# Dependency tracking of the activation tiles by column halves, with both norms done half by half

## The edit

Each chunk of X, XN, HB and YB gets two dependency names, one for columns 0 to 383 and one for the rest, and so do RS and LNT. Squares, the pre-norm's scaling and the post-norm's pair of operations are looped block by block, all 8 chunks of the first block and then all 8 of the second; squares and pre-norm scalings, until now one instruction over all columns of a chunk, become two. All projections name the half that they read or write. The formula for the buffer TMP is unchanged: k is the block's number, so that all pairs of one block use the same TMP.

```diff
-    RX = [R("X%d" % i) for i in range(8)]
-    RXN = [R("XN%d" % i) for i in range(8)]
-    RHB = [R("HB%d" % i) for i in range(16)]
-    RY = [R("Y%d" % i) for i in range(8)]
+    class RB:
+        def __init__(self, name):
+            self.b = [R(name + "a"), R(name + "b")]
+
+        def cols(self, c0, c1):
+            out = []
+            if c0 < 384:
+                out.append(self.b[0])
+            if c1 > 384:
+                out.append(self.b[1])
+            return out
+
+        def all(self):
+            return list(self.b)
+
+    def flat(lst):
+        return [r for x in lst for r in x.all()]
+
+    RX = [RB("X%d" % i) for i in range(8)]
+    RXN = [RB("XN%d" % i) for i in range(8)]
+    RHB = [RB("HB%d" % i) for i in range(16)]
+    RY = [RB("Y%d" % i) for i in range(8)]
...
+    R_RSb = RB("RSb")
+    R_LNTb = RB("LNTb")
...
     def rms_stats(src_fn, rsrc, nt, nch, dsz):
-        for kc in range(nch):
-            act(XN[:, kc, 0:nt], src_fn(kc), AF.Square, [rsrc[kc]], [RXN[kc]])
+        for (b0, bn) in blocks(nt):
+            for kc in range(nch):
+                act(XN[:, kc, b0:b0 + bn], src_fn(kc)[:, b0:b0 + bn], AF.Square, rsrc[kc].cols(b0, b0 + bn),
+                    RXN[kc].cols(b0, b0 + bn))
         for (b0, bn) in blocks(nt):
             for kc in range(nch):
                 mm(PSN[:, 0:bn], ONES[:, :], XN[:, kc, b0:b0 + bn], kc == 0, kc == nch - 1,
-                   [RXN[kc], R_C], [R_PSN])
-            act(LNT[:, b0:b0 + bn], PSN[:, 0:bn], AF.Ln, [R_PSN], [R_LNT], bias=EPS, scale=1.0 / dsz)
-            act(RS[:, b0:b0 + bn], LNT[:, b0:b0 + bn], AF.Exp, [R_LNT], [R_RS], scale=-0.5)
+                   RXN[kc].cols(b0, b0 + bn) + [R_C], [R_PSN])
+            act(LNT[:, b0:b0 + bn], PSN[:, 0:bn], AF.Ln, [R_PSN], R_LNTb.cols(b0, b0 + bn), bias=EPS,
+                scale=1.0 / dsz)
+            act(RS[:, b0:b0 + bn], LNT[:, b0:b0 + bn], AF.Exp, R_LNTb.cols(b0, b0 + bn), R_RSb.cols(b0, b0 + bn),
+                scale=-0.5)
 
     def prenorm(l, i, nt):
-        rms_stats(lambda kc: X[:, kc, 0:nt], RX, nt, 8, D)
-        for kc in range(8):
-            c = nwi(l, i, kc)
-            stt(XN[:, kc, 0:nt], X[:, kc, 0:nt], NW[:, c:c + 1], RS[:, 0:nt], ALU.mult, ALU.mult,
-                [RX[kc], R_RS, R_C], [RXN[kc]])
+        rms_stats(lambda kc: X[:, kc, :], RX, nt, 8, D)
+        for (b0, bn) in blocks(nt):
+            for kc in range(8):
+                c = nwi(l, i, kc)
+                stt(XN[:, kc, b0:b0 + bn], X[:, kc, b0:b0 + bn], NW[:, c:c + 1], RS[:, b0:b0 + bn], ALU.mult, ALU.mult,
+                    RX[kc].cols(b0, b0 + bn) + R_RSb.cols(b0, b0 + bn) + [R_C], RXN[kc].cols(b0, b0 + bn))
 
     def postnorm_residual(l, i, nt, half):
-        rms_stats(lambda kc: YB[:, kc, 0:nt], RY, nt, 8, D)
+        rms_stats(lambda kc: YB[:, kc, :], RY, nt, 8, D)
         wt = NWH if half else NW
-        for kc in range(8):
-            c = nwi(l, i, kc)
-            for bi, (b0, bn) in enumerate(blocks(nt)):
+        for bi, (b0, bn) in enumerate(blocks(nt)):
+            for kc in range(8):
+                c = nwi(l, i, kc)
                 k = (kc * 2 + bi) % 2
                 stt(TMP[k][:, 0:bn], YB[:, kc, b0:b0 + bn], wt[:, c:c + 1], RS[:, b0:b0 + bn], ALU.mult, ALU.mult,
-                    [RY[kc], R_RS, R_C], [R_TMP[k]])
-                tt(X[:, kc, b0:b0 + bn], X[:, kc, b0:b0 + bn], TMP[k][:, 0:bn], ALU.add, [RX[kc], R_TMP[k]], [RX[kc]],
-                   eng=RES_ENG)
+                    RY[kc].cols(b0, b0 + bn) + R_RSb.cols(b0, b0 + bn) + [R_C], [R_TMP[k]])
+                tt(X[:, kc, b0:b0 + bn], X[:, kc, b0:b0 + bn], TMP[k][:, 0:bn], ALU.add,
+                   RX[kc].cols(b0, b0 + bn) + [R_TMP[k]], RX[kc].cols(b0, b0 + bn), eng=RES_ENG)
...
                         mm(pg[:, 0:bn], WS[si][:, kc, 0:128], XN[:, kc, b0:b0 + bn], kc == 0, kc == 7,
-                           [R_WS[si], RXN[kc]], [R_PSA[bi % 2]])
+                           [R_WS[si]] + RXN[kc].cols(b0, b0 + bn), [R_PSA[bi % 2]])
                     for kc in range(8):
                         mm(pu[:, 0:bn], WS[si][:, kc, 128:256], XN[:, kc, b0:b0 + bn], kc == 0, kc == 7,
-                           [R_WSu[si], RXN[kc]], [R_PSB[bi % 2]])
+                           [R_WSu[si]] + RXN[kc].cols(b0, b0 + bn), [R_PSB[bi % 2]])
                     act(SGT[bi % 2][:, 0:bn], pg[:, 0:bn], AF.Silu, [R_PSA[bi % 2]], [R_SGT[bi % 2]])
                     tt(HB[:, jj, b0:b0 + bn], SGT[bi % 2][:, 0:bn], pu[:, 0:bn], ALU.mult,
-                       [R_SGT[bi % 2], R_PSB[bi % 2]], [RHB[jj]])
+                       [R_SGT[bi % 2], R_PSB[bi % 2]], RHB[jj].cols(b0, b0 + bn))
...
-                           [R_WD[di], RHB[jj]], [R_PSC[k]])
+                           [R_WD[di]] + RHB[jj].cols(b0, b0 + bn), [R_PSC[k]])
                     if half == 0:
-                        cpy(YB[:, m, b0:b0 + bn], py[:, 0:bn], [R_PSC[k]], [RY[m]])
+                        cpy(YB[:, m, b0:b0 + bn], py[:, 0:bn], [R_PSC[k]], RY[m].cols(b0, b0 + bn))
                     else:
-                        tt(YB[:, m, b0:b0 + bn], py[:, 0:bn], YB[:, m, b0:b0 + bn], ALU.add, [R_PSC[k], RY[m]],
-                           [RY[m]])
+                        tt(YB[:, m, b0:b0 + bn], py[:, 0:bn], YB[:, m, b0:b0 + bn], ALU.add,
+                           [R_PSC[k]] + RY[m].cols(b0, b0 + bn), RY[m].cols(b0, b0 + bn))
```

More of the change, by code:

```diff
@@ L647, in proj_fm @@
                 mm(ps[:, 0:bn], WS[si][:, kc, coff:coff + 128], XN[:, kc, b0:b0 + bn], kc == 0, kc == 7,
-                   [R_WS[si], R_WSu[si], RXN[kc]], [rps])
+                   [R_WS[si], R_WSu[si]] + RXN[kc].cols(b0, b0 + bn), [rps])
             epi(ps, rps, b0, bn)
@@ L661, in proj_tm_tile @@
                 mm(ps[:, hf * 256:(hf + 1) * 256], XN[:, kc, ti * 128:(ti + 1) * 128], WS[si][:, kc, 0:256],
-                   kc == 0, kc == 7, [R_WS[si], R_WSu[si], RXN[kc]], [rps])
+                   kc == 0, kc == 7, [R_WS[si], R_WSu[si]] + RXN[kc].cols(ti * 128, ti * 128 + 128), [rps])
         cpy(VT2[hb][:, ti, :], ps[:, :], [rps], [R_VT2[hb][ti]])
@@ L678, in out_proj @@
                     mm(py[:, 0:bn], WD[di][:, kc, :], HB[:, kc, b0:b0 + bn], kc == 0, kc == nkc - 1,
-                       [R_WD[di], RHB[kc]], [R_PSC[k]])
-                cpy(YB[:, m, b0:b0 + bn], py[:, 0:bn], [R_PSC[k]], [RY[m]])
+                       [R_WD[di]] + RHB[kc].cols(b0, b0 + bn), [R_PSC[k]])
+                cpy(YB[:, m, b0:b0 + bn], py[:, 0:bn], [R_PSC[k]], RY[m].cols(b0, b0 + bn))
     def decay_tables(sigma, tiles, nt, rbt):
@@ L720, in f @@
             def f(ps, rps, b0, bn):
-                act(dst[:, b0:b0 + bn], ps[:, 0:bn], AF.Silu, [rps], [rdst])
+                act(dst[:, b0:b0 + bn], ps[:, 0:bn], AF.Silu, [rps],
+                    rdst.cols(b0, b0 + bn) if hasattr(rdst, "cols") else [rdst])
             return f
@@ L751, in mixer_even @@
                         mm(PSA[k][0:16, 0:bn], WS[si][:, kc, 0:16], XN[:, kc, b0:b0 + bn], kc == 0, kc == 7,
-                           [R_WS[si], R_WSu[si], RXN[kc]], [R_PSA[k]])
+                           [R_WS[si], R_WSu[si]] + RXN[kc].cols(b0, b0 + bn), [R_PSA[k]])
                     cpy(LR[0:16, b0:b0 + bn], PSA[k][0:16, 0:bn], [R_PSA[k]], [R_LR])
@@ L783, in mixer_even @@
                     proj_fm(si, 0, nt, epi_f)
-                    ts(LNT[:, 0:nt], FS[:, 1, 0:nt], -1.0, 1.0, ALU.mult, ALU.add, [R_FS[1]], [R_LNT])
+                    ts(LNT[:, 0:nt], FS[:, 1, 0:nt], -1.0, 1.0, ALU.mult, ALU.add, [R_FS[1]], R_LNTb.all())
                     sigma = 1.0
@@ L821, in mixer_even @@
                        [R_BS[4 + c]])
-                    tt(BS[:, c, 0:nt], LNT[:, 0:nt], FS[:, 2, 0:nt], ALU.mult, [R_LNT, R_FS[2]], [R_BS[c]])
-                    tt(KDB[:, c, 0:nt], LNT[:, 0:nt], FS[:, 3, 0:nt], ALU.mult, [R_LNT, R_FS[3]], [R_KDB[c]])
+                    tt(BS[:, c, 0:nt], LNT[:, 0:nt], FS[:, 2, 0:nt], ALU.mult, R_LNTb.all() + [R_FS[2]], [R_BS[c]])
+                    tt(KDB[:, c, 0:nt], LNT[:, 0:nt], FS[:, 3, 0:nt], ALU.mult, R_LNTb.all() + [R_FS[3]], [R_KDB[c]])
             if dbg < 6:
@@ L926, in stage_c @@
                 yo = mixer * 4
-                rh = [RHB[yo + i] for i in range(4)]
+                rh = [r for i in range(4) for r in RHB[yo + i].cols(ti * 128, ti * 128 + 128)]
                 tt(YALL[:, yo:yo + 4, cs], TMP[1][:, :].rearrange("p (a n) -> p a n", a=4), YALL[:, yo:yo + 4, cs],
@@ L1029, in epi_g @@
                     def epi_g(ps, rps, b0, bn, d=d):
-                        act(YALL[:, h * 4 + d, b0:b0 + bn], ps[:, 0:bn], AF.Silu, [rps], [RHB[h * 4 + d]])
+                        act(YALL[:, h * 4 + d, b0:b0 + bn], ps[:, 0:bn], AF.Silu, [rps],
+                            RHB[h * 4 + d].cols(b0, b0 + bn))
                     proj_fm(si, u * 128, nt, epi_g)
@@ L1131, in stage_c @@
                         ALU.mult, ALU.mult, [rosrc, R_RT, R_C], [R_TMP[1]])
-                rh = [RHB[h * 4 + i] for i in range(4)]
```

(5 more changed lines are left out.)

## What the kernel has to compute

```python
def rmsnorm(x, w):
    xf = x.astype(jnp.float32)
    y = xf * lax.rsqrt(jnp.mean(xf * xf, axis=-1, keepdims=True) + EPS)
    return (y * w.astype(jnp.float32)).astype(x.dtype)

def swiglu(x, w_gate, w_up, w_down):
    return (jax.nn.silu(x @ w_gate) * (x @ w_up)) @ w_down

for l in range(DEPTH):                      # in trunk
    x = x + 0.5 * rmsnorm(swiglu(rmsnorm(x, nw[0]), ...), nw[1])
    hn = rmsnorm(x, nw[2])
    m = even_mixer(hn, ...) if l % 2 == 0 else odd_mixer(hn, ...)
    x = x + rmsnorm(m, nw[3])
    x = x + 0.5 * rmsnorm(swiglu(rmsnorm(x, nw[4]), ...), nw[5])
```

## The kernel as it stood

| | before |
|---|---|
| median of 3 runs (lowest, highest) | 4846.96 us (4737.23, 5179.32) |
| the profiled execution: its time, its span | 4732.85 us, 4731.2 us |
| spans of the 8 cores | 4712.5 to 4731.2 us |
| granted TensorE clock, by core | 0.823 to 0.828 |
| busy: TensorE matmul, VectorE, ScalarE, GpSimd | 72%, 37%, 30%, 18% |
| chain that ended last: TensorE, VectorE, DMA, ScalarE | 59%, 18%, 8%, 7% |
| in 600 to 900 us: TensorE busy, DMA share | 273.88 of 300 us, 0.97 |

### Profiler output for the unedited kernel

One profiled execution on the slowest core, in us unless ns is written; L12 is line 12 of the kernel. 1 busy time (PEld: TensorE's weight loads), 2 busy tenths in 40 slices (PEclk: granted clock), 3 DMA queues, 4 the chain that ended last, 5 costly groups with the idle time before them and its releaser, 6 DMA issues.

```text
span 4731.2 us, 65618 instructions; the slowest of 8 cores (4712.5 to 4731.2 us)
## 1 busy us (share of the span) xinstructions
PE 3412.1 (72%) x21738; PEld 2094.1 (44%) x21738; DVE 1762.5 (37%) x3560; ACT 1401.9 (30%) x2670; POOL 828.6 (18%) x904
## 2 busy tenths in 40 slices
PE   6864697968696977479787769596435987655487
PEld 3533364535453544245445435373223654332155
DVE  1245413156422133631335631313553133444422
ACT  2234322234321224332223432224333222333221
POOL 3201132201121211023220103131001321000021
PEclk9977798989798988689898879797657988766588
DMA  9824497945498853269794539695336997677587
GB/s 128 81 34 44 43 102 69 104 52 68 57 85 116 83 55 43 36 64 102 68 89 61 70 43 96 100 115 56 60 63 98 121 87 80 156 179 178 173 83 88
DMA packets 1112855, 405.80 MB, mean 86 GB/s; under 512 B 934336, under 2 KB 1067344, under 8 KB 1112528
## 3 DMA queue, kind: packets, MB, share of 16 engines
q0 software_dynamic: 1031504, 286.49, 62.9%
q1 hardware_dynamic: 81024, 115.11, 7.7%
HBM read 632.51 MB, written 55.44 MB: 145 GB/s over the span
## 4 chain that ended last, share of the span: by engine, by line
PE 59%; DVE 18%; DMA 8%; ACT 7%; issue 6%; SPq 1%; DVEq 1%; ACTq 0%; POOLq 0%
PE PS L495 59%; DVE TMP L524 5%; DVE X L512 3%; DMA ret_s<-S0F 2%; DVE YB L512 2%; ACT YB L508 2%; DMA S0F<-sret 2%; DVE S0F L524 1%; DVE PT L512 1%; DVE XN L524 1%; DVE YB L777 1%; DMA X<-xT 1%; ACT XN L508 1%; ACT L508 1%; SPq L488 1%
## 5 line engine op out<-in xcount | busy, mean ns | idle before, releaser
L495 PE MATMUL PS<-XN,WS 128*128 128x384 bf16 (+1 forms) x10992 | 1836.8, 330 | 240.0 <-ACT YB L508 90.7
L495 PEld LDWEIGHTS PS<-XN,WS 128*128 128x128 bf16 x10992 | 1100.3, 101 | 940.5 <-issue 366.4
L495 PE MATMUL PS<-HB,WD 128*128 128x384 bf16 (+1 forms) x5376 | 844.7, 320 | 25.9 <-DVE HB L512 24.5
L512 DVE TENSOR_TENSOR HB<-SGT,PS 128x384 bf16<-128x384 f32 (+1 forms) x528 | 281.0, 532 | 1327.5 <-PE PS L495 1290.7
L495 PEld LDWEIGHTS PS<-HB,WD 128*128 128x128 bf16 x5376 | 529.4, 99 | 336.8 <-issue 41.8
L508 ACT ACTIVATE SGT<-PS 128x384 f32<-128x384 f32 (+1 forms) x528 | 248.5, 473 | 982.0 <-PE PS L495 980.2
L495 PE MATMUL PS<-XN,ONES 128*128 128x384 bf16 (+1 forms) x576 | 171.5, 411 | 436.2 <-ACT XN L508 392.4
L492 POOL DMA_DIRECT2D WS<-wg x264 | 231.5, 877 | 1402.5 <-PE PS L495 1399.1
L508 ACT ACTIVATE YB<-PS 128x384 f32<-128x384 f32 (+2 forms) x432 | 204.0, 472 | 486.3 <-PE PS L495 447.0
L495 PEld LDWEIGHTS PS<-XN,ONES 128*128 128x128 bf16 x576 | 62.0, 112 | 537.0 <-issue 523.1
L492 POOL DMA_DIRECT2D WD<-wd x192 | 203.3, 1060 | 473.0 <-PE PS L495 470.8
(11 more groups left out here) (107 smaller groups left out, 2632.1 us busy)
## 6 DMA issues: line engine op xcount, KB each, us to landing
WS<-wg POOLq DMA_DIRECT2D x264, 256.0 KB, 5.3
WS<-wu POOLq DMA_DIRECT2D x264, 256.0 KB, 6.3
WD<-wd POOLq DMA_DIRECT2D x192, 352.0 KB, 5.9
WS<-owin POOLq DMA_DIRECT2D x72, 512.0 KB, 6.3
S0F<-sret SPq DMA_DIRECT2D x64, 512.0 KB, 4.6
ret_s<-S0F SPq DMA_DIRECT2D x128, 256.0 KB, 3.9
WS<-ewin POOLq DMA_DIRECT2D x30, 512.0 KB, 5.7
WD<-owout POOLq DMA_DIRECT2D x24, 512.0 KB, 7.5
```

The lines of the kernel that those rows point to most:

```text
L495: return S.op("pe", lambda e, o=out, l=lhsT, r=rhs, a=start, b=stop: e.matmul(o, l, r, start=a, stop=b), reads, writes, cost=max(fsz(rhs), ...
L512: return S.op(eng, lambda e, o=out, a=in0, b=in1, p=op: e.tensor_tensor(out=o, in0=a, in1=b, op=p), reads, writes, cost=fsz(out) / 960.0 + ...
```

## Forecast, written ahead of the run

Where the change acts, a serial chain between two matmul stages was taken as the bound. 18 boundaries at 6 to 7 us (108 to 126 us) and perhaps 15 us from HB: 4733 - 125 = about 4610 us, between 4530 and 4710.

## On the chip

Change in run time: -2.4%.

| | before | after |
|---|---|---|
| median of 10 runs (lowest, highest) | 4798.31 us (4737.23, 5199.35) | 4626.9 us (4617.05, 4931.99) |
| ratio, 95% interval | | 0.9755 (0.9742 to 0.9767): faster |
| the profiled execution: its time, its span | 4732.85 us, 4731.2 us | 4623.49 us, 4622.0 us |
| granted TensorE clock, by core | 0.823 to 0.828 | 0.829 to 0.832 |

Both sets hold a few disturbed runs, which the ratio leaves out; it is therefore not the ratio of the medians. It stands for some 116 us; the two profiled executions differ by 109.4 us.

What follows compares the result with a forecast made beforehand.

Steps and rivals of the forecast that it cites:

- The first half's pairs start about 3.5 us sooner: Post-norm, each boundary: first half's statistics no longer wait for the second's, so its VectorE pairs start about 3.5 us sooner.
- VectorE does all 16 pairs first, and the statistics that run under them hide most of 6.3 us: Boundary: pre-norm statistics of the first half run under the post-norm pairs of the second, hiding most of 6.3 us.
- The count of 18: Number of boundaries between matmul stages, 144/8 = 18, by which the net gain of one boundary was multiplied.
- The shared TMP costs 2.7 us a boundary: Post-norm pairs: each scaling waits for the addition before it, about 0.17 us with lost overlap, 2.7 us a boundary.
- XN in pieces lets the last piece and the fenced mixers come some 6 us sooner: Pre-norm: XN written in pieces of about 0.55 us instead of 0.968, so last piece and fenced mixers come 6 us sooner.
- Down projections start on the first half of HB, the gated products, 15 us: Down projections: they may start on the first half of HB, perhaps 15 us in all.
- the 108 to 126 forecast: All boundaries: net gain of 6 to 7 us a boundary, 18 times, 108 to 126 us.
- The strongest case against: Boundary chain: new order hides no statistics; dependent pairs (18 times 2.7 us) and split squares' fixed cost give near 4800 us.
- late weights: TensorE: weights arriving too late for the earlier matmuls would only give the gain back; no size given.

## Looking back

### Why the prediction was right

The main cause: the pre-norm's statistics of the first column half are now formed while VectorE still finishes the post-norm of the second half. From the last addition into X to the first projection matmul the 15 boundaries where a post-norm leads straight into a pre-norm lost 148.7 - 58.7 = 90 us. With the pre-norm alone made whole-width again, the kernel took as long as before (ratio 1.0001, 0.9981 to 1.0022). The two names for the halves of RS, the norm's small statistics tile, carry much of it: with only those joined under one name, three quarters of the whole gain went (ratio 0.9936), 38 us of it from these 90 and another 38 because the post-norm's pairs started later.

The time forecast was 4610 us with a gain of 125; measured were 4626.9 us and 109 (between the traces) to 116 us (by the ratio). That the sum came so near is in part luck, since terms that failed were made up by others that it did not hold, as the last paragraphs of this section show. Step by step:

- *The first half's pairs start about 3.5 us sooner.* Right in kind, slightly large: from the last sum into YB to the first pair, (116.0 - 60.9)/18 = 3.1 us.
- *VectorE does all 16 pairs first, and the statistics that run under them hide most of 6.3 us.* Right: at the boundary in group 0 that the rows follow, the time from the end of the pairs to the first matmul fell from 7.8 to 0.8 us. The count of 18 was wrong: only 15 post-norms lead straight into a pre-norm; three end a token group, where X is stored and loaded anew.
- *The shared TMP costs 2.7 us a boundary.* Right: the 16 pairs took (382.5 - 332.8)/18 = 2.8 us more. With the buffer chosen by the chunk this went away and the kernel reached 0.9647 of before (0.9624 to 0.967), so the change as written leaves some 50 us lying.
- *XN in pieces lets the last piece and the fenced mixers come some 6 us sooner.* Right: at the hand-overs to mixers the time from the last addition to the first matmul fell from about 14.5 to 8.9 us. The feed-forward blocks gained too, by a way that I had not named. Before, chunk after chunk of XN fed both halves, so that the first four matmul groups (gate and up, of both halves) ended within half a microsecond, and TensorE waited for the first SiLU, whose table load had only begun. Now the first half's groups are done early and the load runs under the second half's matmuls.
- *Down projections start on the first half of HB, the gated products, 15 us.* Wrong, by all of it: this is the term of the sum that failed outright. TensorE's wait for HB did not move, as the waits below show; the six waits are those of the six output projections, where the fence behind a mixer holds TensorE until the last product is in HB. The 24 hand-overs to down projections had lost nothing before.

TensorE's waits for HB and SGT before the change (us in total, times, longest us):

```profile
PE PS L495 <- DVE HB L512: 24.5, 6, 4.8
...
PE PS L495 <- ACT SGT L508: 20.0, 12, 1.7
```

And the same waits after it:

```profile
PE PS L515 <- DVE HB L532: 24.4, 6, 4.8
...
PE PS L515 <- ACT SGT L528: 1.7, 5, 0.4
```

The wait for SGT, the SiLU's result, once in each of 12 feed-forward blocks, fell from 20.0 to 1.7 us, and the blocks, from first matmul to last sum, from 1999.7 to 1979.6 us in sum (median of the cores). With the pre-norm whole-width again the wait was back, 19.9 us in 12 times. So the 15 us missing for HB were made up here.

The whole balance, summed over a core (medians of the cores): the boundaries gave 95 us (55 and 90 less 50) instead of the 108 to 126 forecast, in part because only 15 of the 18 have a hand-over; HB gave nothing; the feed-forward blocks gave 20 us and the changes of token group 8 us, neither of which stood in the sum. The mixers took back 13 us: from their first matmul to the last sum into YB they took 2025 instead of 2011 us. That makes 110 us. The mixers' loss lies in the last three of the six. ScalarE's waits for the retention states that come by DMA grew from 222 to 238 us, which may be part of it; what lengthens the mixers was not tried.

The strongest case against, that the scheduler hides nothing and the dependent pairs lengthen the chain, did not come about: the pairs did lengthen, by 50 us (49 forecast), but the statistics were hidden. Nor did late weights give the gain back: on the slowest cores TensorE's waits for them were 30.6 us before and 34.1 us after.

### What to carry to other kernels

When one stage ends in a reduction that the next must wait for, split both along an axis that the reduction does not cross, down to the names of the small statistics tile: here a single shared name on RS undid three quarters of it. Price a reordered loop also for what rode on the old order; here a buffer index that alternated in one loop order stood still in the other and cost 50 us of the 90 that the overlap gained. And before counting a wait as something to win, look at how often it occurs: 6 waits in a kernel with 24 such hand-overs belong to another place.

### What the runs showed of the hardware

In the post-norm's pairs, a VectorE scaling that waits for the addition just before it starts 0.10 us after that one's end, and one that need not wait for it starts 0.09 us before: 0.19 us for a wait on the engine's own predecessor, as the timelines with the shared and the alternating TMP show. Over the kernel the pairs with the shared buffer took 49.8 us more. The Trainium skill, page "VectorE: DVE Perf Modes", section "The DRAIN you can't avoid", says of a chain of copies that the semaphore after each costs nothing extra; for these pairs, where the instruction waits for its direct predecessor, the measurement differs, and it decides.

Every table load of ScalarE took 1.28 us. At the start of a feed-forward block TensorE stood still for 1.6 to 1.7 us before the change, while the load and the first SiLU ran; after it, with the second half's matmuls at hand, for 0.4 us at most (on the slowest core of each). The same figure for the load itself, 1283 ns, stands in the Trainium skill, page "ScalarE: Activation LUTs", section "What ACT_TABLE_LOAD costs"; this trace agrees.
